# Attention weights turned by VectorE, sums of gate weights by GpSimd, another order of the seven products

## The diff under test

GpSimd makes the four sums of weights of each half, now as w12-w11, w22-(w12-w11), (w22-w12+w11)-w11 and w21-(w22-w12+w11), two of them over the quarters they come from. The products of a half come in the order 2, 1, 3, 7, 6, 4, 5, with three copies by ScalarE between them in place of four, and VectorE's combining makes one sum more. VectorE turns the attention weights in 16 transposes of 32 partitions x 768, eight before it combines the first half and eight after; the products with the values follow branch C. ScalarE begins the second gate half once all 16 are done. The second load of x is issued after the piece gB1, and some places in memory change.

```diff
     plan += [("X0", 1), ("gC0b", 0), ("gC0d", 0), ("gC0a", 0), ("SA0", 1), ("pw", 1), ("pw1", 1), ("gC1b", 0), ("gC1d", 0), ("gC1a", 0), ("St", 1)]
-    plan += [(f"pC{n}", 0) for n in range(4)]
+    plan += [(f"pC{n}", 0) for n in range(4)] + [("o0", 1), ("o1", 1)]
     plan += [("X1e", 1), ("X1o", 1), ("gA0b", 0), ("gA0d", 0), ("gA0a", 0), ("SA1", 1), ("gA1b", 0), ("gA1d", 0), ("gA1a", 0)]
     plan += [("Y0", 1), ("Y1e", 1), ("Y1o", 1)]
     plan += [(f"pA{n}", 0) for n in range(4)]
...
         flat_gm = gm[:, :, :, :].rearrange("p a k t -> p (a k t)")
-        prob = flat_gm[:, 0:H * 384].rearrange("p (h k) -> p h k", h=H)
-        probT = [flat_gm[:, 3072:3456], flat_gm[:, 3456:3840], blk(8)[:, 0:384], blk(8)[:, 384:768]]
+        prob = flat_gm[:, 1024:1024 + H * 384].rearrange("p (h k) -> p h k", h=H)
+        prob_tiles = flat_gm[:, 1024:1024 + H * 384].rearrange("p (n k) -> p n k", k=P)
+        probT = sb("probT", [P, 3 * H, P], over="qk")
...
                 trunk_piece(name)
-
+                if name == "gB1":
+                    sp.wait_ge(full, FULL["o1"])
+                    sp.dma_start(x2, x[0].rearrange("(t p) d -> p t d", p=P)).then_inc(s["x_again"], 16)
             def first_quarter(q):
                 n = QUARTER_PLACE[q]
                 if q == 0:
...
@@ -575,13 +579,45 @@
                     p = prob[:, heads, cols]
                     nc.gpsimd.tensor_tensor(p, p, asum[:, c, heads].unsqueeze(2).to_broadcast([P, 4, cols.stop - cols.start]),
                                             ALU.mult).then_inc(s["prob_ok"], 1)
+            def quarters(n):
+                w = piece(f"g{'CAB'[n // 2]}{n % 2}")
+                return [w[:, k:k + 4, c:c + 256] for k in (0, 4) for c in (0, 256)]
+
+            def weight_sums(n):
+
+                w11, w12, w21, w22 = quarters(n)
+                m = PIECES.index(f"g{'CAB'[n // 2]}{n % 2}")
+                g.wait_ge(loaded[slot_of(m)], trunk_loads(m))
+                if n:
+                    g.wait_ge(s["w_sum_ok"], 4 * n)
+                nc.gpsimd.tensor_tensor(w12, w12, w11, ALU.subtract).then_inc(s["w_sum_ok"], 1)
+                g.wait_ge(s["w_sum_ok"], 4 * n + 1)
+                if n:
+                    g.wait_ge(s["part_full"], 3 * n)
+                nc.gpsimd.tensor_tensor(w_sum2, w22, w12, ALU.subtract).then_inc(s["w_sum_ok"], 1)
+                g.wait_ge(s["w_sum_ok"], 4 * n + 2)
+                nc.gpsimd.tensor_tensor(w_diff3, w_sum2, w11, ALU.subtract).then_inc(s["w_sum_ok"], 1)
+                g.wait_ge(s["w_sum_ok"], 4 * n + 3)
+
+            def last_weight_sum(n):
+                w21 = quarters(n)[2]
+                g.wait_ge(s["part_full"], 3 * n + 1)
+                nc.gpsimd.tensor_tensor(w21, w21, w_sum2, ALU.subtract).then_inc(s["w_sum_ok"], 1)
+
             g.wait_ge(s["prob_ok"], 4)
+            wait_full(g, "av1")
+            weight_sums(0)
             wait_drained(g, "T32_0", "T32_1", "T32_2", "T32_3", "at4", "at5")
             g.wait_ge(s["turned"], 24)
             for half in range(2):
                 rows = slice(64 * half, 64 * half + 64)
                 nc.gpsimd.tensor_copy(invT[rows, :, rows], triT[rows, :, :]).then_inc(s["diag_ok"], 1)
             g.wait_ge(s["diag_ok"], 2)
+            last_weight_sum(0)
+            for n in range(1, 6):
+                weight_sums(n)
+                last_weight_sum(n)
+            g.wait_ge(s["w_sum_ok"], 24)
             g.wait_ge(s["last_quad"], 1)
             g.dma_start(final_b[0:1, :], final_norm_g.rearrange("(o d) -> o d", o=1)).then_inc(s["nf_in"], 16)
             g.wait_ge(s["nf_in"], 16)
...
-                c0 = (h // 2 % 2) * T
-                if h == 0:
-                    wait_drained(pe, "av0", "av1")
-                both = [(slice(64 * i, 64 * i + 64), slice((h + i) * DH, (h + i + 1) * DH), probT[(h + i) % 4]) for i in range(2)]
-                for rows, head, p in both:
-                    pe.matmul(b[rows, c0:c0 + P], va[:, 0, head], p[:, 0:P], start=True, stop=True)
-                for j in range(2):
-                    for rows, head, p in both:
-                        mm = pe.matmul(b[rows, c0 + P:c0 + T], va[:, j, head], p[:, (1 + j) * P:(2 + j) * P],
-                                       start=(j == 0), stop=(j == 1))
-                if h % 4 == 2:
-                    close_fill(f"o{h // 4}", mm)
-
...
@@ -842,21 +841,22 @@
                                        stop=stop and k == 3, skip_group_check=True)
                     return mm
 
+                b = open_fill(f"g{br}{half}b")
+                product(b[:, 0:256], hT[:, 4:8, first], w[:, 4:8, 0:256], True, False)
+                a = open_fill(f"g{br}{half}a")
                 product(a, hT[:, 0:4, first], w[:, 0:4, 0:256], True, False).then_inc(s["part_full"], 1)
                 need("x_sum_ok", 4)
-                need("w_sum_ok", 4 * n + 1)
-                product(d, x_sum[:, 2], w_diff3, True, False).then_inc(s["part_full"], 1)
+                close_fill(f"g{br}{half}b", product(b[:, 256:512], x_sum[3], w[:, 4:8, 256:512], False, True))
                 need("w_sum_ok", 4 * n + 3)
-                need("part_ok", 4 * n + 1)
-                product(a, x_sum[:, 1], w_sum2, False, False).then_inc(s["part_full"], 1)
-                b = open_fill(f"g{br}{half}b")
-                close_fill(f"g{br}{half}b", product(b, hT[:, 4:8, first], w[:, 4:8, 0:256], True, True))
-                need("part_ok", 4 * n + 3)
-                product(a, x_sum[:, 0], w[:, 0:4, 256:512], False, False).then_inc(s["part_full"], 1)
+                d = open_fill(f"g{br}{half}d")
+                product(d, x_sum[2], w_diff3, True, False).then_inc(s["part_full"], 1)
+                need("part_ok", 3 * n + 1)
+                product(a, x_sum[1], w_sum2, False, False).then_inc(s["part_full"], 1)
                 need("w_sum_ok", 4 * n + 4)
-                close_fill(f"g{br}{half}d", product(d, hT[:, 4:8, second], w_diff4, False, True))
-                need("part_ok", 4 * n + 4)
-                close_fill(f"g{br}{half}a", product(a, x_sum[:, 3], w[:, 4:8, 256:512], False, True))
+                need("part_ok", 3 * n + 2)
+                close_fill(f"g{br}{half}d", product(d, hT[:, 4:8, second], w[:, 4:8, 0:256], False, True))
+                need("part_ok", 3 * n + 3)
+                close_fill(f"g{br}{half}a", product(a, x_sum[0], w[:, 0:4, 256:512], False, True))
 
             def branch_part(br, y, n):
                 w = need_piece(f"p{br}")
@@ -907,6 +907,25 @@
             close_fill("St", mm)
             wait_drained(pe, "pw", "pw1")
             branch("C", y_pool)
+
+            def attention_values(n):
+
+                b = open_fill(f"o{n}")
+                for i in range(2):
+                    h = 4 * n + 2 * i
+                    both = [(slice(64 * x, 64 * x + 64), slice((h + x) * DH, (h + x + 1) * DH), 3 * (h + x)) for x in range(2)]
+                    for rows, head, tile in both:
+                        pe.matmul(b[rows, i * T:i * T + P], va[:, 0, head], probT[:, tile, :], start=True, stop=True)
+                    for j in range(2):
+                        for rows, head, tile in both:
+                            mm = pe.matmul(b[rows, i * T + P:(i + 1) * T], va[:, j, head], probT[:, tile + 1 + j, :],
+                                           start=(j == 0), stop=(j == 1))
+                close_fill(f"o{n}", mm)
+
+            need("probT_ok", 16)
+            wait_drained(pe, "av0", "av1")
+            attention_values(0)
...
-            for h in range(H):
-                wait_full(a, f"pt{h}")
-                free(a.activation(probT[h % 4], bank(f"pt{h}")[:, 0:384], ACT.Copy), f"pt{h}")
-            for i in range(2):
-                move(bt[:, 2 * i:2 * i + 2, :].rearrange("p c t -> p (c t)"), f"o{i}")
...
-                c0 = 512 * half
-                for source, count, to in (("a", 1, part1), ("d", 2, part7), ("a", 3, part16), ("a", 4, part165)):
-                    a.wait_ge(s["part_full"], 4 * n + count)
+                for m, (source, to) in enumerate((("a", part1), ("d", part7), ("a", part16))):
+                    a.wait_ge(s["part_full"], 3 * n + m + 1)
                     a.activation(to, bank(f"g{br}{half}{source}")[:, 0:256], ACT.Copy).then_inc(s["part_ok"], 1)
 
...
+                need("sum_ok", 2 * n + 1)
+                sigmoid(0, 0)
                 wait_full(a, f"g{br}{half}a")
-                free(sigmoid(0, 256, bank(f"g{br}{half}a")[:, 0:256]), f"g{br}{half}a")
-                need("sum_ok", n + 1)
-                sigmoid(1, 256, gates[:, 1, c0 + 256:c0 + 512])
-                wait_drained(a, f"g{br}{half}d")
-                sigmoid(1, 0, gates[:, 1, c0:c0 + 256]).then_inc(s["gate_ok"], 1)
+                free(a.activation(part165, bank(f"g{br}{half}a")[:, 0:256], ACT.Copy), f"g{br}{half}a")
+                wait_drained(a, f"g{br}{half}d", f"g{br}{half}b")
+                sigmoid(1, 0)
```

(137 more changed lines are left out.)

## What the kernel has to compute

```python
p = jax.nn.softmax(jnp.concatenate([s_sel, s_own], axis=-1), axis=-1)
o = ... + jnp.einsum('bhql,bhld->bhqd', p[..., MOBA_TOPK * L:], v_own)   # 8 heads x 64
...
gates = jax.nn.sigmoid(z[..., GATE_OFF:GATE_OFF + GATE_COLS])            # z = h @ W_in, 3 x 1024 gate columns
proj = jnp.einsum('bsiw,iwd->bsid', ys, w_branch[l])                     # ys: attention, RWKV, pooling
merged = jnp.sum(gates * proj, axis=2)
x = x + merged @ w_out[l]
x = x + hier_moe(rmsnorm(x), ...)                                        # 32 experts, 192 MB of weights
```

## Where the time went without the edit

| what | value |
|---|---|
| median of three runs | 769.46 us |
| profiled execution, its own time | 768.82 us |
| span of the profile | 767.1 us |
| PE busy / VectorE busy / ScalarE busy / GpSimd busy | 606.2 / 220.8 / 117.1 / 36.3 us |
| DMA moved | 245.80 MB, 320 GB/s over the span |
| values' products (L803, L806), between the transposes | 156.88 to 161.77 us |
| pooling groups on VectorE | 164.15 to 172.95 us |
| first gate half C0 on TensorE | 163.53 to 175.84 us |
| TensorE reaches branch C | 192.50 us |
| second load of x issued | 286.26 us |
| experts' stream: windows 280 to 330 us | 410 to 421 GB/s |
| experts' stream: window 330 to 340 us, DMA share 0.72 | 286 GB/s |
| experts' stream: windows 350 to 400 us | 424 to 443 GB/s |

### Its profile

The page is one execution under the profiler, slowest core; times in us unless marked ns, Lnnn a source line. Parts: engine busy times, 40 slices in busy tenths (PEclk is TensorE's granted clock), DMA queues, the critical chain, the costliest instruction groups (busy, mean ns, idle before and its releaser), DMA issues.

```text
span 767.1 us, 9624 instructions
## 1 busy us (share of the span) xinstructions
PE 606.2 (79%) x4103; PEld 350.8 (46%) x4103; DVE 220.8 (29%) x439; ACT 117.1 (15%) x276; POOL 36.3 (5%) x83
## 2 busy tenths in 40 slices
PE   7999999999999999998866566566466566566655
PEld 6888864988586774654232131132132122122112
DVE  1548467893434472254110010010001001001002
ACT  2324042443022221212000000000000000000002
POOL 8400002010000000000000000000000000000001
PEclk9999999999999999999988788778769769879888
DMA  9932350003443499989999999999999999999994
GB/s 372 392 110 110 111 218 3 4 1 110 172 158 109 129 395 428 422 316 442 420 431 436 431 435 427 429 434 434 432 427 432 434 434 431 427 431 436 435 420 199
DMA packets 16241, 245.80 MB, mean 320 GB/s; under 512 B 1744, under 2 KB 1744, under 8 KB 6864
## 3 DMA queue, kind: packets, MB, share of 16 engines
q1 hardware_dynamic: 16032, 245.05, 76.4%
q10 hardware_dynamic: 144, 0.26, 0.1%
q0 software_dynamic: 32, 0.00, 0.0%
HBM read 244.26 MB, written 1.05 MB: 320 GB/s over the span
## 4 chain that ended last, share of the span: by engine, by line
PE 58%; DMA 37%; DVE 2%; issue 1%; SPq 1%; ACT 0%; DVEq 0%
DMA ring<-in_exp_w_dram 34%; PE ps L619 11%; PE ps L841 9%; PE ps L1093 9%; PE ps L866 5%; PE ps L1148 4%; PE ps L984 4%; DMA ring<-in_last_quad_w_dram 3%; PE ps L733 1%; PE ps L758 1%; PE ps L628 1%; PE ps L747 1%; PE ps L717 1%; PE ps L1122 1%; PE ps L1066 1%
## 5 line engine op out<-in xcount | busy, mean ns | idle before, releaser
L1093 PE MATMUL ps<-ring,xg 128*32 128x512 f32 x468 | 125.7, 720 | 43.7 <-DMA arena<-in_exp_w_dram 43.7
L1093 PE MATMUL ps<-late,xg 128*32 128x512 f32 x224 | 63.2, 728 | 48.6 <-DMA ring<-in_exp_w_dram 48.6
L1995 DVE TENSOR_TENSOR hid<-silu,ps 128x512 f32<-128x512 f32 x8 | 5.5, 686 | 245.6 <-PE ps L1093 209.9
L1148 PE MATMUL ps<-ring,hidT 128*32 128x512 f32 x204 | 58.5, 709 | 16.6 <-DMA arena<-in_exp_w_dram 16.6
L1093 PEld LDWEIGHTS ps<-ring,xg 128*32 128x32 f32 x468 | 29.2, 130 | 90.4 <-DMA arena<-in_exp_w_dram 48.9
L619 PE MATMUL ps<-hT,ring 128*128 128x256 f32 x320 | 69.9, 380 | 0.1
L619 PEld LDWEIGHTS ps<-hT,ring 128*128 128x128 f32 x320 | 60.6, 190 | 9.4 <-issue 0.8
L1093 PEld LDWEIGHTS ps<-late,xg 128*32 128x32 f32 x224 | 15.4, 131 | 95.0 <-issue 74.2
L1093 PE MATMUL ps<-arena,xg 128*32 128x512 f32 x192 | 55.5, 744 | 0.0
L841 PE MATMUL ps<-ring,x_sum 128*128 128x256 f32 x192 | 44.4, 379 | 0.0
L1148 PE MATMUL ps<-late,hidT 128*32 128x512 f32 x96 | 26.8, 721 | 18.2 <-DMA ring<-in_exp_w_dram 18.2
(11 more groups left out here) (365 smaller groups left out, 817.1 us busy)
## 6 DMA issues: line engine op xcount, KB each, us to landing
ring<-in_exp_w_dram SPq DMA_DIRECT2D x18, 4096.0 KB, 22.7
ring<-in_trunk_dram SPq DMA_DIRECT2D x18, 2048.0 KB, 8.4
late<-in_exp_w_dram SPq DMA_DIRECT2D x9, 4096.0 KB, 19.7
arena<-in_exp_w_dram SPq DMA_DIRECT2D x8, 4096.0 KB, 29.2
ring<-in_exp_w_dram SPq DMA_DIRECT2D x5, 2048.0 KB, 21.9
arena<-in_exp_w_dram SPq DMA_DIRECT2D x3, 2048.0 KB, 11.9
arena<-in_exp_w_dram SPq DMA_DIRECT2D x8, 512.0 KB, 11.2
late<-in_exp_w_dram SPq DMA_DIRECT2D x8, 512.0 KB, 12.0
```

The costliest lines, as they stand in the source:

```text
L1093: mm = pe.matmul(ps[strip(e), 4 + g, :], xg[b][:, k, strip(e)], w, start=(k == 0), stop=(k == KD - 1))
L1148: mm = pe.matmul(ps[strip(e), 5 + n, :], hidT[:, k, strip(e)], w, start=(k == 0), stop=(k == HC - 1))
```

## Measured

The edit cost 1.8% of the run time.

The changed kernel takes 783.18 us (median of four runs, 782.29 to 783.93) against 769.61 us before in the same comparison: 13.6 us slower, a ratio of 1.0176 with an interval of 1.0158 to 1.0193.

A forecast was written before the change was run, and what follows sets the result against it. TensorE's delay through the first two gate halves was taken to count, shifting the later weight stream. Second half's end at 188.5 to 192.8 against 191.44, plus 3.2 us of values: 0.3 to 4.6 late, likeliest 3.5; 773.0 us, range 769.0 to 776.5.

The forecast's parts named there:

- The path: First two gate halves: VectorE's pooling groups, then eight transposes, free the second half's product 1 bank; ScalarE waits for all sixteen.
- with GpSimd busy from 161 to 170 the pooling groups stretch by up to 4 us: VectorE before the second gate half: GpSimd disturbs it, so pooling groups of 8.8 us lengthen by up to 4 us.
- A transpose of 32x768 was put at 0.8 us: VectorE's 16 added transposes: 0.8 us each, estimated from traced ones of 128 and 256 columns, 13 us in all.
- the worse case of the forecast: Late end of the ranges: bank freed at 179.6, sixteen transposes done at 187, second gate half ends at 192.8 us.
- the 5.1 of the forecast: End of the second gate half on TensorE: three products still follow ScalarE's copy of product 1's bank, 5.1 us.
- The start: VectorE ahead of the x sums and pooling groups: it leaves its last corner turns at 154.5 us.
- The products of attention weights and values, put at 3.2 us: TensorE: these products, about 3.2 us, only move behind branch C and are added to the second half's end.
- what is saved: TensorE: 24 transposes removed, 1.46 us for the first twelve, about 3.1 us with the rest.
- the time without stalls: If pooling groups aren't disturbed and a 32x768 transpose takes 0.5 us: stalls vanish, 3.1 us stay saved, 766.4 us.
- GpSimd keeps up: GpSimd in the gate halves: a sum of 1024 columns about 2 us, 8 us per half against 12 us of products.
- the second load of x gives nothing: Load of 1 MB, 2.4 us, moves ahead of the weight stream but only widens its short gap near 338 us.

## Review

### Why the prediction was right in direction and wrong in size

The prediction named the path: VectorE does the pooling groups, then eight transposes, then frees the bank, then eight more, and TensorE waits three ways for it. It forecast slower with 0.62, at 773.0 us in a range of 769.0 to 776.5. The measured time is 783.18 us, 13.6 us over before where 3.5 were forecast. The path and its order held; two terms on it were too small, a third was missing, and VectorE started on it later than was reckoned.

- **Main cause of the outcome.** VectorE's work around the first gate's two halves, C0 and C1, makes TensorE wait three times, for 5.3, 2.1 and 2.5 us. Two parts of the change make that work long: four of GpSimd's sums block VectorE, and 16 transposes sit in front of the bank that TensorE needs. With those four sums cut short the kernel took 776.70 us, with the transposes cut short 775.38, with both 766.93, beside 783.18 uncut and 770.24 for the kernel before. Together they cost 16.9 us: from the start of C0 to the branch behind C1 TensorE needs 29.0 us in the kernel before, 45.9 in the changed one, and 29.0 with both cut. The rest of the change gains 3.3 us.
- **The step that failed: "with GpSimd busy from 161 to 170 the pooling groups stretch by up to 4 us".** They stretched by 8.4 us, from 8.2 to 16.6 (8.8 to 17.2 with the reciprocal in front of them). The step rested on two rows of before: a sum of VectorE at 1.52 us beside a GpSimd copy and one at 0.69 alone. The prediction read a disturbance from them, and no working of it leads to 4 us. But GpSimd's row was two copies, of 1.21 us from 154.66 and of 1.39 us from 155.93. VectorE's two sums beside them started at 154.90 and 156.34, so each had 1.0 us left until the end of a copy, and ended 0.5 us behind it. The right reading is a wait until the other instruction's end. Then each of GpSimd's sums of 2.35 us costs VectorE almost its whole length: the four instructions caught took 8.4 us longer than in the kernel before. The Trainium skill, "SBUF — State Buffer", section "Who interferes with whom", says that a VectorE instruction with two inputs in SBUF contends with a GpSimd instruction that reads SBUF, and that the lock on the pair of ports they share is exclusive. The trace agrees: an instruction with 4 columns took 2.30 us beside a sum, and 0.16 alone.
- **A transpose of 32x768 was put at 0.8 us.** It takes 0.97, and the next begins 1.0 us after it. The two shorter sizes of before, 0.302 and 0.404 us, gave the slope over 128 columns only, and the shorter one has another shape. From the first transpose to the last, with the combining of the first half between, it was 17.9 us, where the worse case of the forecast had 15.3.
- **The clock wasn't reckoned.** TensorE is nearly idle from 172.6 to 177.9 us, and behind that the granted clock is 0.50 from 178 to 182 us, TensorE's lower level, 1.2 of 2.4 GHz. Behind the third wait, where TensorE is idle from 193.8 to 196.2 us, it is 0.68 from 196 to 200: the three last products of C1 took 7.1 us in place of the 5.1 of the forecast. With the waits filled by matmuls that nothing reads, about as long as the waits, the clock stayed at 1.00, the three took 5.4 us, and the kernel took 781.76 us. The interval of that time overlaps the changed kernel's.
- **The start.** VectorE left the last of its earlier transposes at 156.0, not 154.5. About 0.7 us of that was there before VectorE's and GpSimd's work differs from the kernel before (at 135 us); the rest is two waits for TensorE, 0.58 us at 148 and 0.25 us at 153, whose cause stays open.
- These add up: C1 was forecast to end by 192.8 in the worse case and ended at 203.3. The 10.5 us between them are 6.1 until the pooling groups' end (177.8 in place of 171.7; 1.5 of them are the late start and 4.4 the stretch beyond the forecast 4), 2.7 in transposes and combining, 1.7 in the products behind them. The products of attention weights and values, put at 3.2 us, took 2.8.
- **Right: what is saved.** TensorE's transposes were put at 3.1 us, and the time without stalls at 766.4. With the four sums and the transposes cut the kernel took 766.93 us, 3.3 under before. So the time that the prediction gave for the case that GpSimd doesn't disturb VectorE and a transpose takes 0.5 us holds; that case itself didn't come about.
- **Right: GpSimd keeps up.** A sum takes 2.35 us, not 2.0, and none of TensorE's waits is for one. That GpSimd has time was never the question; what it does to VectorE was.
- **Right: the second load of x gives nothing.** It is issued at 250.73 in place of 286.26, and TensorE's lateness of 15.3 us at 334 us is still 15.3 at the first long DMA wait. That it was worth nothing was not tried by itself.

A small wait came in part from the same source later on: branch B waits 1.3 us for VectorE. In VectorE's work ahead of it one sum of 128x256 takes 0.97 us beside a GpSimd sum, and 0.41 alone; that is 0.6 of the 1.3 us, and the rest isn't assigned.

### What to carry to other kernels

Where one instruction is slower beside another engine's, compare the extra time with what is left of the other's instruction before reading it as a ratio: a wait and a slowdown look alike in one row, and give very different sums. Work moved to GpSimd is not free for VectorE even if GpSimd has all the time in the world, so put it beside instructions of VectorE that take an operand from PSUM, beside its transposes, or beside its idle time. And before a block of 8 us is put in front of a short step that frees a bank, look at who stands behind that bank.

### What the runs showed of the hardware

- VectorE's blocked instructions have two SBUF inputs: at 128x255 they took 2.56 us and at 128x4 2.30 us beside a GpSimd sum of 2.35 us, 0.42 and 0.16 us alone.
- Instructions with one input in PSUM weren't blocked: two sums of 128x512 from PSUM took 1.29 us beside GpSimd's multiplications, and as long before them. Nor were the transposes: eight took 7.98 us with two of GpSimd's sums beside them, 7.97 without.
- With GpSimd's sums in parts, VectorE copies of 2 to 4 columns within SBUF took 0.68 to 0.69 us, where they take 0.16 us alone; copies of 1 column took 0.14 us, as always. The Trainium skill, "SBUF — State Buffer", section "Who interferes with whom", says that copies can enter a two-port mode and then contend with GpSimd; the runs agree for more than one column.
- Four GpSimd sums of 128x1024 take 2.35 us each; sixteen of 128x256, put in their place, take 13.1 us together, so a quarter costs 0.82 us, not 0.59.
- Matmuls that nothing reads, put into TensorE's waits, kept its granted clock at 1.00 where it had been 0.76 from 176 to 204 us, and won 1.4 us by the medians (781.76 beside 783.18, with intervals that overlap); twice as many of them lost 10.3 us.
